# Two residual blocks in float32 on one core: turns of the next norm between a stage's last sums, later parameter loads, new instruction lists

### What is the reference?

```python
for i in range(2):                                   # first block
    h = rms_norm(x, ln_attn_g[i])
    q, k, v, ... = split(h @ w_in[i])                # 1024 -> 3072
    x = x + concat([y_diff, y_moba]) @ w_out[i]
    x = x + conv_ffn(rms_norm(x, ln_ffn_g[i]), w_up[i], conv_w[i], conv_b[i], w_down[i])
for l in range(2):                                   # second block
    x = x + 0.5 * swiglu(rms_norm_2(x, ffn1_norm[l]), ...)        # inner width 2816
    h = rms_norm_2(x, mix_norm[l])
    ...                                              # attention, recurrence, gates
    x = x + merged @ w_out[l]
    x = x + 0.5 * swiglu(rms_norm_2(x, ffn2_norm[l]), ...)
```

### Which lines change?

It moves calls within the lists of four engines and alters a few waits; no product, load or tile is added or dropped.

- At the end of a feed-forward, `turn_next` 0 to 3 stand between the last sums instead of behind them; at the end of an attention or mixer, `turn_x` 0 to 3 stand ahead of the last `out_part`.
- VectorE makes the low parts 0 to 3 of the next norm (`low_next`) between its last adds, and its first adds stand ahead of the next stage's `lo`.
- ScalarE makes the first high parts ahead of the squares of `x`.
- At the start the second half of the first weights is loaded ahead of the second half of `x`, GpSimd's parameter loads wait until four high parts exist, `part(0, 0)` stands ahead of the turns of the second half of `x`, and `turn_params(2)` and `(3)` stand four to six parts later.
- Other calls of the three compute engines' lists stand a few places earlier or later; most of these lines are left out below.

```diff
             sp.dma_start(halves0[:, 0:2, :], wv[:, 0:2, 0:CW]).then_inc(ld_first, 16)
+            sp.dma_start(halves0[:, 2:4, :], wv[:, 2:4, 0:CW]).then_inc(raw_full[0], 16)
             sp.dma_start(x[:, :, CW:D], xv[:, :, CW:D]).then_inc(ld_x2, 16)
-            sp.dma_start(halves0[:, 2:4, :], wv[:, 2:4, 0:CW]).then_inc(raw_full[0], 16)
...
             pool.dma_start(relb, a["rel_bias"]).then_inc(ld_rel, 16)
+
+            pool.wait_ge(hi_ready, 4)
             for kind, dst, src in param_loads(a, prow):
...
                 last_half(u0, f, 0, 1, 1)
                 last_half(u0, f, 1, 0, 0)
+                turn_next(where, n, 0)
+                turn_next(where, n, 1)
                 last_half(u0, f, 1, 0, 1)
+                turn_next(where, n, 2)
+                turn_next(where, n, 3)
                 last_half(u0, f, 1, 1, 0)
                 last_half(u0, f, 1, 1, 1)
-                turn_next(where, n, 0)
-                turn_next(where, n, 1)
-                turn_next(where, n, 2)
-                turn_next(where, n, 3)
...
                 turn_params(0)
                 turn_params(1)
+                part(0, 0)
                 turn_x(where, 0, 4)
                 turn_x(where, 0, 5)
                 turn_x(where, 0, 6)
                 turn_x(where, 0, 7)
-                part(0, 0)
+                rel_table()
                 part(0, 1)
                 part(0, 2)
-                turn_params(2)
                 part(0, 3)
-                rel_table()
-                turn_params(3)
                 part(1, 0)
                 part(1, 1)
+                turn_params(2)
                 part(1, 2)
+                turn_params(3)
...
                 out_part(3, 0)
-                out_part(3, 1)
                 turn_x(where, 1, 0)
                 turn_x(where, 1, 1)
                 turn_x(where, 1, 2)
                 turn_x(where, 1, 3)
+                out_part(3, 1)
...
-                squares_x(where, n, 0)
                 norm_hi(where, n, 0)
                 norm_hi(where, n, 1)
                 norm_hi(where, n, 2)
-                hi(u0 + 2, 0)
                 norm_hi(where, n, 3)
+                squares_x(where, n, 0)
                 squares_x(where, n, 1)
...
+            def low_next(where, n, k):
+
+                then = after(where, n)
+                if then[0] != (2, LAYERS):
+                    norm_lo(*then, k)
+
...
                 turned_lo(5, 0)
+                add_sum(0, 0)
                 lo(u0 + 34, 0)
+                add_sum(0, 1)
                 lo(u0 + 34, 1)
-                add_sum(0, 0)
-                add_sum(0, 1)
+                low_next(where, n, 0)
                 add_sum(1, 0)
+                low_next(where, n, 1)
+                low_next(where, n, 2)
+                low_next(where, n, 3)
                 add_sum(1, 1)
```

More of the change, by code:

```diff
@@ L762, in ffn_conv @@
                 last_half(u0, f, 1, 0, 0)
+                turn_next(where, n, 0)
+                turn_next(where, n, 1)
                 last_half(u0, f, 1, 0, 1)
[L764 to L767, removed]
                 turn_next(where, n, 2)
                 turn_next(where, n, 3)
+                last_half(u0, f, 1, 1, 0)
+                last_half(u0, f, 1, 1, 1)
             def turn_staged(n, ready, at, banks):
@@ L965, in _ @@
                 part(2, 3)
+                scores(where, 0)
                 part(3, 0)
                 part(3, 1)
-                scores(where, 0)
+                scores(where, 1)
+                part(3, 2)
+                part(3, 3)
                 turned(2)
-                part(3, 2)
-                scores(where, 1)
-                part(3, 3)
                 scores(where, 2)
@@ L975, in _ @@
                 part(4, 0)
+                scores(where, 3)
                 part(4, 1)
-                scores(where, 3)
                 part(4, 2)
@@ L1134, in _ @@
                 part(0, 0)
-                part(0, 1)
                 turn_x(where, 1, 5)
                 turn_x(where, 1, 6)
+                part(0, 1)
                 turn_x(where, 1, 7)
                 part(0, 2)
+                forget_logits()
                 part(0, 3)
                 part(1, 0)
-                forget_logits()
                 turned(0)
@@ L1153, in _ @@
                 part(3, 0)
+                turned(1)
                 part(3, 1)
-                turned(1)
                 part(3, 2)
                 part(3, 3)
+                lru_linear(1)
                 part(4, 0)
-                lru_linear(1)
-                turned(2)
                 part(4, 1)
                 part(4, 2)
+                turned(2)
                 part(4, 3)
@@ L1165, in _ @@
                 part(5, 1)
+                turned(3)
                 part(5, 2)
-                turned(3)
-                lru_linear(2)
                 part(5, 3)
                 part(6, 0)
+                lru_linear(2)
                 part(6, 1)
+                turned(4)
                 part(6, 2)
-                turned(4)
                 part(6, 3)
@@ L1178, in _ @@
                 part(7, 2)
+                turned(5)
                 part(7, 3)
                 part(8, 0)
-                turned(5)
                 part(8, 1)
+                part(8, 2)
                 forget_sums()
-                part(8, 2)
                 part(8, 3)
@@ L1187, in _ @@
                 part(9, 1)
+                turned(6)
                 part(9, 2)
                 part(9, 3)
-                turned(6)
                 gate_part(0, 0)
                 turned(7)
+                scores(where, 0)
                 gate_part(0, 1)
-                scores(where, 0)
                 gate_part(0, 2)
+                gate_part(0, 3)
+                gated_part(0, 0)
                 scores(where, 1)
-                gate_part(0, 3)
                 turn(where, 0)
-                gated_part(0, 0)
                 gated_part(0, 1)
-                weigh(where, 0)
                 scores(where, 2)
                 gated_part(0, 2)
+                weigh(where, 0)
                 gated_part(0, 3)
+                gate_part(1, 0)
                 scores(where, 3)
-                gate_part(1, 0)
                 gate_part(1, 1)
@@ L1332, in ffn_plain @@
                 norm_hi(where, n, 7)
+                hi(u0 + 2, 0)
                 hi(u0 + 2, 1)
                 hi(u0 + 3, 0)
+                deviation_x(where, n)
                 hi(u0 + 3, 1)
-                deviation_x(where, n)
                 hi(u0 + 4, 0)
                 hi(u0 + 4, 1)
+                hi(u0 + 5, 0)
                 silu(0, 0)
-                hi(u0 + 5, 0)
+                silu(0, 1)
                 hi(u0 + 5, 1)
-                silu(0, 1)
                 turned_hi(0, 0)
@@ L1428, in ffn_conv @@
                 norm_hi(where, n, 3)
+                squares_x(where, n, 0)
+                squares_x(where, n, 1)
                 norm_hi(where, n, 4)
                 norm_hi(where, n, 5)
-                squares_x(where, n, 1)
                 norm_hi(where, n, 6)
@@ L1638, in _ @@
                 norm_hi(where, 0, 2)
+                hi_first(0, 0)
                 norm_hi(where, 0, 3)
                 hi_first(0, 1)
+                squares_x(where, 0, 0)
+                squares_x(where, 0, 1)
+                norm_hi(where, 0, 4)
                 hi_first(1, 0)
                 hi_first(1, 1)
-                norm_hi(where, 0, 4)
                 norm_hi(where, 0, 5)
+                deviation_x(where, 0)
                 norm_hi(where, 0, 6)
                 norm_hi(where, 0, 7)
-                squares_x(where, 0, 0)
                 hi(u0 + 2, 0)
@@ L1650, in _ @@
                 hi(u0 + 3, 0)
[L1651 to L1654, removed]
                 hi(u0 + 3, 1)
                 hi(u0 + 4, 0)
+                stage_chunk(0, 0)
                 stage_chunk(0, 1)
+                hi(u0 + 4, 1)
                 squares_of(0)
-                hi(u0 + 4, 1)
+                hi(u0 + 5, 0)
                 deviations(0)
-                lambda_exps()
-                hi(u0 + 5, 0)
-                rnn_logs()
                 store(0, 0)
+                stage_chunk(1, 0)
+                hi(u0 + 5, 1)
+                wf_high()
                 store(0, 1)
-                hi(u0 + 5, 1)
-                stage_chunk(1, 0)
-                hi(u0 + 6, 0)
                 stage_chunk(1, 1)
                 squares_of(1)
-                deviations(1)
+                hi(u0 + 6, 0)
                 hi(u0 + 6, 1)
                 hi(u0 + 7, 0)
+                deviations(1)
+                lambda_exps()
                 hi(u0 + 7, 1)
@@ L1676, in _ @@
                 store(1, 1)
-                hi(u0 + 8, 0)
+                rnn_logs()
                 stage_chunk(2, 0)
                 stage_chunk(2, 1)
+                hi(u0 + 8, 0)
                 squares_of(2)
                 hi(u0 + 8, 1)
+                hi(u0 + 9, 0)
```

(332 more changed lines are left out.)

115 lines of the change are left out of this document (58 added, 57 removed).

### What does the profiler show before the change?

How to read it: one execution, slowest core, us unless ns; L and a number is a source line. 1 busy time by engine, 2 the same in 40 slices (tenths; PEclk the granted TensorE clock), 3 DMA queues, 4 the chain that set the end, 5 groups by cost and what they waited for, 6 DMA issues and landing times.

```text
span 1897.4 us, 24659 instructions
## 1 busy us (share of the span) xinstructions
PE 1869.0 (98%) x9700; PEld 1582.5 (83%) x9700; DVE 1215.5 (64%) x1789; ACT 1084.8 (57%) x1564; POOL 44.1 (2%) x63
## 2 busy tenths in 40 slices
PE   7999999999999999999999999999999999999999
PEld 6779998878999788888888888888888888888887
DVE  6768778676777645557875654555455698565444
ACT  7766556776555543468865544354435886545442
POOL 2000000000000000000020100000000002000000
PEclk9999999999999999999999999999999999999999
DMA  7535565454565455554554655554554446454553
GB/s 246 189 112 178 178 200 178 157 160 168 183 200 178 164 192 199 179 177 155 194 193 157 226 174 199 187 187 171 187 199 159 175 155 232 162 194 157 178 200 111
DMA packets 157773, 340.92 MB, mean 180 GB/s; under 512 B 6182, under 2 KB 19083, under 8 KB 157147
## 3 DMA queue, kind: packets, MB, share of 16 engines
q1 hardware_dynamic: 154400, 327.24, 50.3%
q0 software_dynamic: 2800, 11.91, 2.0%
q10 hardware_dynamic: 459, 0.20, 0.0%
HBM read 338.24 MB, written 1.09 MB: 179 GB/s over the span
## 4 chain that ended last, share of the span: by engine, by line
PE 90%; DVE 4%; ACT 3%; issue 1%; DMA 1%; ACTq 0%; DVEq 0%
PE bank L470 28%; PE bank L472 28%; PE bank L471 28%; DVE w_lo L2016 1%; PE bank L554 1%; DMA raw<-in_w_in 1%; PE bank L780 1%; PE bank L519 1%; ACT w_hi L1268 1%; PE bank L824 1%; PE bank L803 1%; PE bank L868 1%; DMA tmp<-in_conv_w 0%; PE bank L1035 0%; ACT tmp L1527 0%
## 5 line engine op out<-in xcount | busy, mean ns | idle before, releaser
L2016 DVE TENSOR_TENSOR w_lo<-raw,w_hi 128x1024 fp32r<-128x1024 f32 x620 | 734.4, 1221 | 166.5 <-ACT w_hi L1268 158.6
L1268 ACT ACTIVATE w_hi<-raw 128x1024 fp32r<-128x1024 f32 x620 | 634.5, 1054 | 348.6 <-PE bank L472 254.7
L470 PE MATMUL bank<-w_hi,r_hi 128*128 128x512 f32 x1344 | 534.3, 398 | 4.3 <-DVE r_lo L2040 3.4
L472 PE MATMUL bank<-w_hi,r_lo 128*128 128x512 f32 x1344 | 524.4, 390 | 0.0
L471 PE MATMUL bank<-w_lo,r_hi 128*128 128x512 f32 x1344 | 523.7, 390 | 0.0
L470 PEld LDWEIGHTS bank<-w_hi,r_hi 128*128 128x128 f32 x1344 | 252.7, 188 | 59.5 <-issue 4.4
L472 PEld LDWEIGHTS bank<-w_hi,r_lo 128*128 128x128 f32 x1344 | 252.4, 188 | 53.7
L471 PEld LDWEIGHTS bank<-w_lo,r_hi 128*128 128x128 f32 x1344 | 252.9, 188 | 49.6
L470 PE MATMUL bank<-w_hi,z_hi 128*128 128x512 f32 x656 | 259.3, 395 | 0.0
L472 PE MATMUL bank<-w_hi,z_lo 128*128 128x512 f32 x656 | 256.0, 390 | 0.0
L471 PE MATMUL bank<-w_lo,z_hi 128*128 128x512 f32 x656 | 255.6, 390 | 0.0
(11 more groups left out here) (218 smaller groups left out, 1593.9 us busy)
## 6 DMA issues: line engine op xcount, KB each, us to landing
raw<-in_w_in SPq DMA_DIRECT2D x79, 1024.0 KB, 5.2
raw<-in_ffn_w_down SPq DMA_DIRECT2D x44, 1024.0 KB, 5.0
raw<-in_w_up SPq DMA_DIRECT2D x40, 1024.0 KB, 5.3
raw<-in_ffn_w_gate SPq DMA_DIRECT2D x40, 1024.0 KB, 5.2
raw<-in_ffn_w_up SPq DMA_DIRECT2D x40, 1024.0 KB, 5.4
raw<-in_w_down SPq DMA_DIRECT2D x22, 1024.0 KB, 4.8
raw<-in_w_out SPq DMA_DIRECT2D x16, 1024.0 KB, 5.0
raw<-in_w_o_rnn SPq DMA_DIRECT2D x8, 1024.0 KB, 6.3
```

The source lines that it names most:

```text
L470: pe.matmul(out_, lh, rh, start=start, stop=False, skip_group_check=True)
L472: return pe.matmul(out_, ll, rh, start=False, stop=stop, skip_group_check=True)
L1268: A_(w_hi[:, n % NH, :], raw[:, u % NS, HALF * h:HALF * (h + 1)], ACT.Copy).then_inc(hi_ready, 1)
L2016: return V.tensor_tensor(dst, src, hi.bitcast(F32), ALU.subtract)
```

### How long did it take before?

| what | value |
|---|---|
| median of three runs | 1901.28 us (1900.73 to 1901.36) |
| profiled execution, its own time | 1899.21 us |
| its span | 1897.4 us |
| TensorE matmul busy | 1869.0 us, 98% |
| TensorE weight load busy | 1582.5 us, 83% |
| VectorE busy | 1215.5 us, 64% |
| ScalarE busy | 1084.8 us, 57% |
| granted TensorE clock | 1.0 |
| DMA | 340.92 MB, mean 180 GB/s |

### Faster or slower?

The kernel now needs 0.85% more time.

| | before | changed |
|---|---|---|
| median | 1901.15 us (1900.73 to 1901.36, 4 runs) | 1917.26 us (1911.24 to 1917.93, 4 runs) |
| profiled execution, its own time | 1899.21 us | 1911.24 us |
| its span | 1897.4 us | 1909.5 us |
| TensorE matmul busy | 1869.0 us | 1868.5 us |
| span less TensorE busy | 28.4 us | 41.0 us |

The ratio is 1.0085, with a 95% interval of 1.0073 to 1.0098: 16 us slower, where 6 us less was forecast. The profiled execution is the quickest of the four; the others have a mean granted clock of 0.994 to 0.996 and times of 1916.85 to 1917.93 us.

A forecast was written before the change was run, and what follows sets the result against it. The prediction took TensorE to bound the kernel, with about 28 us of the span not busy. It summed 4 + 3 + 1 - 2 = 6 us gained, for 1895 us, with a range of 1887 to 1902 us.

The forecast's parts named there:

- TensorE bounds the kernel: Whole kernel: TensorE's matmuls are busy for all but about 28 us of the span, so only those can be won.
- The other list moves: Remaining moves within the engines' lists: 1 us gained against 2 us of new waits.
- The stage ends: Where TensorE waits for low parts of the turned `x`: about 4 of 6.2 us over nine waits should go.
- The way to lose that was named: At nine stage ends new turns wait for VectorE's adds, 0.7 us each; with no gain at the start, about 1903 us.
- The start: Kernel start: 3 us won of 7.1 us, 4.6 us waiting for conv_w and 2.5 us for the second half of `x`.

### Why was the prediction wrong?

The main cause of the measured outcome is one moved line. In the plain feed-forward stages ScalarE's list now makes the first high part of the third weight unit behind all eight high parts of `x`. VectorE's list has the low part of that unit ahead of low parts 4 to 7 of `x`, so these are held until the last tile of `x` has been turned and rounded and the weight half has been rounded and split. TensorE idles 3.55 us in each of the four plain stages, 14.2 us, and the granted clock then falls to half at some of these waits, at 1.7 us a fall. With that one line of ScalarE put back ahead of high part 4 the kernel took 1895.54 us, and with VectorE's line moved behind low part 7 instead 1895.49 us, against 1917.26 us for the change; the hold alone, put into the kernel of before, took 1921.27 us against 1899.7 us. The traces add up: the traced execution of the change took 1911.24 us and that with ScalarE's line put back 1895.56 us, and the long waits, 14.2 us, with one fall of the clock more, 1.7 us, account for these 15.7 us to within 0.2 us.

Point by point:

- That TensorE bounds the kernel: right. Its busy time moved by 0.5 us, its idle time by 12.6 us (28.4 to 41.0), in the profiled execution.
- "The other list moves I count as 1 us gained against 2 us of new waits": this is the step that failed. They were priced as a lump, without following any list against another. In it lay the 14.2 us of the hold. Both halves stand in the lists: the `hi` moved from behind high part 2 to behind high part 7 (the diff printed ahead of the prediction shows only that it goes, and leaves out where it comes back), and the `lo` stands ahead of `norm_lo` 4 on the other engine, as it did before.
- The clock: not in the prediction. The kernel of before ran at a mean of 1.000 in its profile, the change at 0.998 there and at 0.994 to 0.996 in its other runs. At 1916 us a mean of 0.995 stands for some 10 us of missing clock, against 4 us at 0.998; that is about the 6.4 us between 1911.24 and 1917.68 us. At which waits the clock fell in those other runs isn't known, since the trace is of one execution.
- The stage ends, with turns, low parts and high parts moved ahead, priced at 4 of 6.2 us: the mechanism was right, the size too large. In the kernel of before, these moves alone took 1897.36 us against 1899.7 us, a gain of 2.3 us (interval 0.9 to 4.6 us), because the turns now wait 4.5 us for the adds in eight places.
- The way to lose that was named, a `lo` of 1.22 us between the first two adds that makes the turns wait 0.7 us at each of nine stage ends, 6.3 us in all: the wait is there, but it is 3.7 us over eight places, and the stage ends gained in spite of it. It wasn't the cause of the loss.
- The start, priced at 3 of 7.1 us: 2.5 us of these were misread. They are the wait of the first eight turns, at 5.53 us, for the first half of `x`, not the second; the change moves nothing ahead of it, and it is 2.5 us as before. So 4.6 us of waits for conv_w were left to win from, and they went to 3.4 us. Part of even this is scatter: the second group of conv_w's turns starts at 12.08 to 12.70 us in the three traces with the old start (the kernel before, the hold alone and the stage ends alone) and at 11.58 to 11.87 us in the three with the new one. The first weight matmul starts 2.8 us earlier, at 11.85 instead of 14.61 us, but part of that is only the turns of the second half of `x`, which now run behind it. The start wasn't run alone; the change with the hold mended is 1.8 us under the stage ends alone (1895.54 against 1897.36 us), and the intervals of their ratios overlap, so start and remaining list moves together are worth about that and no more is settled.

With its hold mended the change takes 1895.54 us, the forecast time of 1895 us, but partly by luck: it gains 4.2 us on the 1899.7 us measured beside it, where 6 us on 1901.28 us were forecast, the stage ends gave less than their price, and what the start gave by itself isn't settled.

The Trainium skill, on the page "TensorE: Matmul & The Clock Gate", in the section "Part 1: The HAM clock gate", gives the clock gate two states, a cold one of 1.2 GHz and a warm one of 2.4 GHz, and calls its ratio binary. The stretches here agree: the granted clock is 0.50 or 1.00, with a value between only in the microsecond at either end of a fall.

### What carries over to other kernels?

When calls move in the lists of engines that wait for one another, follow each consumer that stands first behind the move: here a call of 1.05 us on ScalarE, moved behind five more high parts, held low parts on VectorE that had nothing to do with it, and through them TensorE for 3.55 us. Compare the place of a weight's rounding among the parts that the first matmuls need in both lists: in the two mended kernels it stood behind as many parts of `x` on ScalarE as on VectorE (four, or all eight), and with eight on ScalarE against four on VectorE the loss came. And a wait of some microseconds on a TensorE that is otherwise full can cost more than its length: in the traces here 1.7 us more each time that the clock fell at it.

### What did the runs show of the hardware?

The clock fell shortly after the matmuls came back or shortly before, and not at each of the same waits: at 3.55 us of idle time it fell twice in four in the profile of the change, and four times in four with the hold alone. In the change the first fall came about 0.5 us after the matmuls (0.69 in the microsecond from 639 us, matmuls from 638.84 us), the other about 0.5 us ahead of them (0.76 in that from 1086 us, matmuls from 1086.98 us). It didn't take one wait of that length either. In the kernel with ScalarE's line put back it fell at 104 us, where TensorE was busy for 1.01 of 3 us, with a run of six matmuls between two idle stretches of 0.89 and 1.10 us (stretches of its TensorE, columns as above):

```profile
102.00:105.00 3.00, 1.01 (x10) 0.95 0.02 5
105.00:108.00 3.00, 3.00 (x12) 0.50 0.00 0
108.00:109.00 1.00, 1.00 (x5) 0.95 0.00 0
```

The profile of the change has the same six matmuls between idle stretches of the same 0.89 and 1.10 us, and there the clock stayed at 1.00. So the same waits can cost a fall in one execution and none in another; what decides it, these runs don't show. Each fall in these traces kept the clock at half for about 3.4 us and took 1.7 us of work.
